# Neighbourhood attention: tiles of 8 rows by 16 columns of queries, with values regrouped through DRAM

## The edit

The queries and latent tokens are regrouped so that a unit holds 8 rows by 16 columns. Its latent keys are then 32 columns by 8 rows, 256 keys instead of 512. The mLSTM stage stores q in the order of blocks of 16 columns and k (and v, by a round trip through DRAM) in the order of columns; for that, its chunks in layer 0 are 512 and 256 columns wide instead of 384 and 384. The values of the latent tokens are written to DRAM in two transfers of 512 KB each, and the stage waits for them; the neighbourhood stage reads them back in seven transfers of 256 KB, one for each start of a group of 16 columns that is used. Biases become three tables of 128 x 256 for each head. The product with the gate in the close reads its result in the blocked order and writes it back in token order.

```diff
+        for order, first, spans in ((by_block, 8, CHUNKS[0:len(qchunks)]), (by_column, 12, CHUNKS)):
+            for i in range(2):
+                new = feature_parts(m, first // 2 + 14 + i, m.tiles[:, first + 2 * i:first + 2 + 2 * i], spans, by_act)
+                for p in new:
+                    p.hold = norm.done()
+                    if p.n == S:
+                        p.store = lambda act, x, out=p.out, order=order: act.activation(order(out), by_token(order, x), ACT.Copy,
+                                                                                        scale=UNSCALE)
+                parts += new
...
+        latent_value = parts[-3]
...
+        def values_out(sp):
+            by_col = m.columns.rearrange("(c t i) f -> i c t f", c=GRID, t=S // P)
+            yield latent_value.t1 + 1.5
+            sp.wait_ge(d.out["act"], latent_value.nth)
+            for i in range(2):
+                sp.dma_start(by_col[i], tokens(m, 1)[GRID * i:GRID * i + GRID, 0:S // P, :]).then_inc(written, 16)
+            yield d.end + 20.0
+            sp.wait_ge(written, 32)
...
+QCOLS, KCOLS = 16, 32
+ROWS = S // GRID
+KEY_COL = [min(max(QCOLS * b - QCOLS // 2, 0), GRID - KCOLS) for b in range(GRID // QCOLS)]
+BIAS_OF = (0, 1, 1, 2)
...
+def by_block(x):
+    return x.rearrange("p (b r c) -> p r b c", b=GRID // QCOLS, r=ROWS)
...
+def by_column(x):
+    return x.rearrange("p (c r) -> p r c", r=ROWS)
...
+    columns = {0: v[:, 0], 16: v[:, 1], 32: v[:, 2], 48: v[:, 3], 8: between[0], 24: between[1], 40: between[2]}
...
-        d = Dense(m, wt, parts, (6, 7), dsems, extra=10.0 + sum(4.3 if t < 4 else 1.6 for h, t in units))
-        weight = [1.0 if t < 4 else 0.45 for h, t in units]
+        d = Dense(m, wt, parts, (6, 7), dsems, extra=10.0 + sum(3.0 if t < 4 else 1.6 for h, t in units))
+        weight = [1.0 if t < 4 else 0.55 for h, t in units]
...
-        keys = lambda t: T if t < 4 else L
+        keys = lambda t: 2 * L if t < 4 else L
...
-                    pe.matmul(ps[:, 2, 0:L], qc[0], kc[0][:, S:T], start=True, stop=True, skip_group_check=True
-                              ).then_inc(first_half, 1)
-                    pe.matmul(ps[:, 1, :], qc[1], kc[1][:, 0:S], start=True, stop=True, skip_group_check=True)
-                    pe.matmul(ps[:, 0, :], qc[0], kc[0][:, 0:S], start=True, stop=True, skip_group_check=True)
-                    pe.wait_ge(first_half, halves_before[u] + 1)
-                    pe.matmul(ps[:, 2, L:2 * L], qc[1], kc[1][:, S:T], start=True, stop=True, skip_group_check=True
-                              ).then_inc(scored, 1)
...
+                spans = [(ROWS * KEY_COL[t], ROWS * KEY_COL[t] + L), (S, T)] if t < 4 else [(S, T)]
+                for i, (a, b) in enumerate(spans):
+                    for c in range(2):
+                        out = pe.matmul(ps[:, c, i * L:(i + 1) * L], qc[c], kc[c][:, a:b], start=True, stop=True,
+                                        skip_group_check=True)
+                out.then_inc(scored, 1)
...
-                    step(dve.scalar_tensor_tensor(e[:, :, 0:S], ps[:, 0:2, :], SCALE64, tables[h][:, :, j0:j0 + S],
+                    step(dve.scalar_tensor_tensor(e[:, :, 0:L], ps[:, 0:2, 0:L], SCALE64, tables[h][:, :, BIAS_OF[t], :],
...
-                    pe.wait_ge(copied, 2 * u + c)
+                    if u >= 1:
+                        pe.wait_ge(copied, 2 * u + c - 1)
                     for i in range(keys(t) // P):
-                        out = pe.transpose(ps[:, 3 + i // 4, (i % 4) * P:(i % 4 + 1) * P], W[c][:, i * P:(i + 1) * P],
-                                           m.ident[:, :])
+                        out = pe.transpose(ps[:, 3 + c, i * P:(i + 1) * P], W[c][:, i * P:(i + 1) * P], m.ident[:, :])
...
-                b0, nb = (0, 6) if t < 4 else (4, 2)
-                for i in range(nb):
+                blocks = [columns[KEY_COL[t] + QCOLS * j] for j in range(2)] if t < 4 else []
+                blocks += [v[:, 4], v[:, 5]]
+                if u == 0:
+                    pe.wait_ge(moved, 16 * len(columns))
+                for i, block in enumerate(blocks):
...
+        def shifts(sp):
+            yield -9.0
+            for first, block in columns.items():
+                sp.dma_start(block, m.columns[ROWS * first:ROWS * first + P]).then_inc(moved, 16)
...
-                dve.tensor_tensor(t2[:, h % 2, 0:ntok], y[:, h, 0:ntok], z[:, h, 0:ntok], ALU.mult).then_inc(multiplied, 1)
+                out = dve.tensor_tensor(by_token(by_block, t2[:, h % 2, 0:S]), by_block(y[:, h, 0:S]), by_token(by_block, z[:, h, 0:S]),
+                                        ALU.mult)
```

More of the change, by code:

```diff
@@ L1390, in mlstm_window @@
     z, o = m.tiles[:, 4:8], m.tiles[:, 28:32]
-    own = ("row0", "row1", "half", "th", "og")
+    own = ("row0", "row1", "half", "th", "og", "vout")
     with stage(nc, *(f"ml_{x}" for x in ATTENTION + DENSE + own), *(f"dn_{x}" for x in HEADNORM)) as (block, *sems):
@@ L1394, in mlstm_window @@
         asems, dsems, nsems = sems[:na], sems[na:na + nd], sems[na + nd + no:]
-        *rows_in, half_gated, tanh_done, out_gated = sems[na + nd:na + nd + no]
+        *rows_in, half_gated, tanh_done, out_gated, written = sems[na + nd:na + nd + no]
         def pre(dve, u, unit, step, a, reg):
@@ L1484, in broadcast @@
                 sp.dma_start(GB[h % 2], m.rows[h:h + 1, :].to_broadcast([P, 2 * T])).then_inc(rows_in[h % 2], 16)
+        def values_out(sp):
[6 more added lines that the diff above has]
+            sp.wait_ge(written, 32)
         @block.sync
         def _(sp):
-            weave(broadcast(sp), norm.selectors(sp), d.fetch(sp))
+            weave(broadcast(sp), norm.selectors(sp), d.fetch(sp), values_out(sp))
         @block.tensor
@@ L1504, in _, with by_token @@
             weave(a.pools(gp))
+QCOLS, KCOLS = 16, 32
+ROWS = S // GRID
+KEY_COL = [min(max(QCOLS * b - QCOLS // 2, 0), GRID - KCOLS) for b in range(GRID // QCOLS)]
+BIAS_OF = (0, 1, 1, 2)
+NBIAS = 3 * ROWS * KCOLS
+def by_block(x):
+    return x.rearrange("p (b r c) -> p r b c", b=GRID // QCOLS, r=ROWS)
+def by_column(x):
+    return x.rearrange("p (c r) -> p r c", r=ROWS)
+def by_token(order, x):
+    return x.rearrange("p (r b c) -> p r b c", r=ROWS, c=QCOLS) if order is by_block else x.rearrange("p (r c) -> p r c", r=ROWS)
 def neighbour_window(nc, m, l, wt, with_ctx):
@@ L1511, in neighbour_window @@
     ps = m.ps
-    E = [m.E[:, u, :].rearrange("p (c k) -> p c k", c=2) for u in range(2)]
+    E = [m.E[:, u, 0:4 * L].rearrange("p (c k) -> p c k", c=2) for u in range(2)]
     W, WT = (m.W, m.tiles[:, 20]), m.WT
@@ L1516, in neighbour_window @@
     nu = ntok // P
-    tables = [m.GB[:, 0:28 * GRID]] + [m.xa[:, i * 28 * GRID:(i + 1) * 28 * GRID] for i in range(3)]
-    tables = [b.rearrange("p (c x) -> p c x", c=2) for b in tables]
-    spare = m.xa[:, 3 * 28 * GRID:]
+    tables = [m.GB[:, 0:2 * NBIAS]] + [m.xa[:, i * 2 * NBIAS:(i + 1) * 2 * NBIAS] for i in range(3)]
+    tables = [b.rearrange("p (c n k) -> p c n k", c=2, n=3) for b in tables]
+    spare = m.xa[:, 6 * NBIAS:]
+    between = [spare[:, T:T + S]] + [m.E[:, u, 4 * L:4 * L + S] for u in range(2)]
+    columns = {0: v[:, 0], 16: v[:, 1], 32: v[:, 2], 48: v[:, 3], 8: between[0], 24: between[1], 40: between[2]}
     units = [(h, t) for h in range(KB) for t in range(nu)]
@@ L1523, in neighbour_window @@
     slots = [spare[:, 0:384], spare[:, 384:768]] if with_ctx else [spare[:, 0:S]]
-    names = DENSE + ("bias0", "bias1", "bias2", "bias3", "ms", "sc", "half", "st", "pre", "exp", "wa", "tr", "cp", "pv", "out")
+    names = DENSE + ("bias0", "bias1", "bias2", "bias3", "ms", "sc", "moved", "st", "pre", "exp", "wa", "tr", "cp", "pv", "out")
     with stage(nc, *(f"na_{x}" for x in names), *(f"mn_{x}" for x in HEADNORM)) as (block, *sems):
         dsems, biased, msteps = sems[0:3], sems[3:7], sems[7]
-        scored, first_half, steps, pre_done, exp_done, weighted, transposed, copied, valued, stored = sems[8:18]
+        scored, moved, steps, pre_done, exp_done, weighted, transposed, copied, valued, stored = sems[8:18]
         norm = HeadNorm(m, sems[18:], 2.0, m.tiles[:, 16:20], vec(m, "ml_g", l), m.tiles[:, 28:32], ntok,
@@ L1561, in scores @@
                 kc = [k[64 * c:64 * c + 64, h, :] for c in range(2)]
-                if t < 4:
-                    pe.matmul(ps[:, 2, 0:L], qc[0], kc[0][:, S:T], start=True, stop=True, skip_group_check=True
-                              ).then_inc(first_half, 1)
-                    pe.matmul(ps[:, 1, :], qc[1], kc[1][:, 0:S], start=True, stop=True, skip_group_check=True)
-                    pe.matmul(ps[:, 0, :], qc[0], kc[0][:, 0:S], start=True, stop=True, skip_group_check=True)
-                    pe.wait_ge(first_half, halves_before[u] + 1)
-                    pe.matmul(ps[:, 2, L:2 * L], qc[1], kc[1][:, S:T], start=True, stop=True, skip_group_check=True
-                              ).then_inc(scored, 1)
```

(49 more changed lines are left out.)

## What the kernel has to compute

```python
NA_KH_MAX = 8
NA_KW = 16
NA_QB = 16
NA_KBW = NA_QB + NA_KW
...
    kh = min(NA_KH_MAX, rows)
    ncb = GRID_W // NA_QB
    qcol = np.arange(GRID_W).reshape(ncb, NA_QB)
    kc0 = np.clip(np.arange(ncb) * NA_QB - NA_KW // 2, 0, GRID_W - NA_KBW)
    kcol = kc0[:, None] + np.arange(NA_KBW)[None, :]
    cs = np.clip(qcol - NA_KW // 2, 0, GRID_W - NA_KW)
    col_ok = (kcol[:, None, :] >= cs[:, :, None]) & (kcol[:, None, :] < cs[:, :, None] + NA_KW)
```

## Baseline

| what | value |
|---|---|
| time, median of 3 runs | 3273.53 us (3271.12 to 3280.67) |
| profiled execution: its own time / span | 3280.03 us / 3278.3 us |
| PE (TensorE) busy | 3121.2 us, 95% of the span |
| DVE (VectorE) busy | 1852.4 us, 57% |
| ACT (ScalarE) busy | 1291.0 us, 39% |
| HBM read, written | 260.93 MB, 4.24 MB: 81 GB/s over the span |

### One profiled run, no edit

How to read it: one execution, slowest core, us unless ns; L and a number is a source line. 1 busy time by engine, 2 the same in 40 slices (tenths; PEclk the granted TensorE clock), 3 DMA queues, 4 the chain that set the end, 5 groups by cost and what they waited for, 6 DMA issues and landing times. The chain is left out here.

```text
span 3278.3 us, 48150 instructions
## 1 busy us (share of the span) xinstructions
PE 3121.2 (95%) x19628; PEld 1883.8 (57%) x19628; DVE 1852.4 (57%) x3230; ACT 1291.0 (39%) x2383; POOL 96.1 (3%) x180
## 2 busy tenths in 40 slices
PE   7999989999999999999999998999999899999998
PEld 4576756756666556756656455455444656664444
DVE  6238668565634555768577466664333548853334
ACT  3234434344432324444445344343222327842322
POOL 0000002100000000001000000000000001100000
PEclk9999999999999999999999999999999999999999
DMA  7411111121122221121221332222223320022222
GB/s 307 155 53 40 40 63 62 58 66 39 47 91 82 83 79 66 40 76 68 66 81 62 116 129 78 77 91 92 101 92 113 115 91 1 2 92 101 103 93 88
DMA packets 50182, 270.49 MB, mean 83 GB/s; under 512 B 6277, under 2 KB 9989, under 8 KB 29357
## 3 DMA queue, kind: packets, MB, share of 16 engines
q1 hardware_dynamic: 49789, 267.29, 23.3%
q10 hardware_dynamic: 176, 0.13, 0.0%
HBM read 260.93 MB, written 4.24 MB: 81 GB/s over the span
## 5 line engine op out<-in xcount | busy, mean ns | idle before, releaser
L313 PE MATMUL banks<-h_sb,wsplit_sb 128*128 128x512 f16 (+2 forms) x8256 | 1574.9, 348 | 46.7 <-PEq L86 16.3
L313 PEld LDWEIGHTS banks<-h_sb,wsplit_sb 128*128 128x128 f16 x8256 | 801.6, 98 | 775.9 <-issue 95.5
L298 DVE SCALAR_TENSOR_TENSOR wsplit_sb<-ring_sb,wsplit_sb 128x1024 f16<-128x1024 f32 (+2 forms) x428 | 471.0, 1115 | 439.8 <-ACT wsplit_sb L288 437.1
L288 ACT ACTIVATE wsplit_sb<-ring_sb 128x1024 f16<-128x1024 f32 (+2 forms) x428 | 404.9, 962 | 624.1 <-PE banks L313 602.8
L313 PE MATMUL banks<-quads,wsplit_sb 128*128 128x512 f16 (+2 forms) x3300 | 590.3, 337 | 4.6 <-PEq L86 4.6
L313 PEld LDWEIGHTS banks<-quads,wsplit_sb 128*128 128x128 f16 x3300 | 321.8, 98 | 255.7 <-issue 11.6
L313 PE MATMUL banks<-wsplit_sb,h_sb 128*128 128x256 f16 x2112 | 240.4, 274 | 0.0
L313 PEld LDWEIGHTS banks<-wsplit_sb,h_sb 128*128 128x128 f16 x2112 | 207.3, 99 | 31.5 <-issue 6.0
L532 ACT ACTIVATE quads<-banks 128x256 f32<-128x256 f32 (+2 forms) x214 | 98.8, 464 | 304.5 <-PE banks L313 304.0
L619 PE MATMUL banks<-quads 64*128 64x256 f32 (+3 forms) x432 | 111.1, 501 | 20.9 <-DVE W_sb L1432 13.8
L1637 ACT ACTIVATE work_sb<-banks 128x768 f32<-128x768 f32 (+1 forms) x80 | 58.0, 725 | 173.6 <-PE banks L1648 133.0
(11 more groups left out here) (340 smaller groups left out, 3085.8 us busy)
## 6 DMA issues: line engine op xcount, KB each, us to landing
ring_sb<-in_w_in SPq DMA_DIRECT2D x52, 1024.0 KB, 4.8
ring_sb<-in_w_ffn SPq DMA_DIRECT2D x44, 1024.0 KB, 4.8
ring_sb<-in_w_merge SPq DMA_DIRECT2D x48, 768.0 KB, 4.4
ring_sb<-in_w_ffn SPq DMA_DIRECT2D x32, 704.0 KB, 4.1
quads<-in_w_mod SPq DMA_DIRECT2D x12, 1024.0 KB, 24.5
x_sb<-in_w_mod SPq DMA_DIRECT2D x12, 1024.0 KB, 7.5
ring_sb<-in_w_ab SPq DMA_DIRECT2D x12, 1024.0 KB, 5.0
ring_sb<-in_w_nsa SPq DMA_DIRECT2D x10, 1024.0 KB, 4.9
```

Of the source, the lines that this page charges most:

```text
L288: act.activation(m.wsplit[:, s, 0, half * n:half * n + n], m.ring[:, s, half * n:half * n + n], ACT.Copy, scale=WSCALE).then_inc(w.hi[s], 1)
L298: dve.scalar_tensor_tensor(m.wsplit[:, s, 1, half * n:half * n + n], m.ring[:, s, half * n:half * n + n], WSCALE, m.wsplit[:, s, 0, half * ...
L313: mm = pe.matmul(p.bank, *p.terms(k, pw, px), start=(p.opens and k == 0 and z == 0), stop=(p.closes and k == p.depth - 1 and z == 2))
```

## Expected

TensorE was taken to bound the kernel where the change acts. From 3273.5 us, 45 came off for 32 units and about 8 was added for the round trip: 3236.5, predicted as 3237 us, range 3222 to 3254.

## On the chip

Change in run time: -1.4%.

The changed kernel took 3229.73 us (median of 4 runs, 3228.34 to 3231.95) against 3274.31 us before: 44.6 us less, a ratio of 0.9863 with a 95% interval of 0.9848 to 0.9878. The profiled executions lie a little further apart: spans of 3230.2 and 3278.3 us, a difference of 48.1 us, as the profiled execution of before is 6 us above its median. The median of before is now that of four runs, 3274.31 us, instead of 3273.53.

What follows compares the result with a forecast made beforehand.

Steps and rivals of the forecast that it cites:

- The main cause: Where the change acts, TensorE is the bound, so what a unit takes off TensorE should come off the time.
- The unit: Neighbourhood stage: a latent unit costs about 4.5 us; a third goes, 1.4 us taken, so 32 units give 45 us.
- The second set of transposes: In a latent unit before: six transposes at 0.80 us, like the first set; both sets go from 1.60 to about 1.07.
- They should not become the limit: VectorE and ScalarE, whose tiles shrink with the keys, should not become the limit; no size given.
- The round trip: Latent values through DRAM: write wait adds 2 to 4 us a layer, seven reads 1 to 2; about 8 together.
- the exposure: End of the mLSTM stage: the stage waits for the write beyond 5.5 us of token products, 2 to 4 us a layer.
- the landing of a weight load: A megabyte takes 4.8 us for a weight load; the scattered write of latent values may take twice that.
- The rival: 2.8 MB a layer of extra traffic exposed at 81 GB/s: 70 us in all, about 3298 us; chance of slower 0.04.

## Afterwards

### Why the prediction was right, and which terms were off

The forecast was 3237 us (3222 to 3254), faster; measured were 3229.73 us. The main cause is the one it named: TensorE is the limit of both neighbourhood stages, and about 30% less work for it per latent unit comes off the time. With TensorE's work alone cut in the kernel before (512 keys scored, four transposes and four value blocks for each head, softmax still on 768) the two stages lost 41.4 us and the kernel 36.9 us; with the softmax work alone cut to 512 keys they lost 9.6 us, and the kernel 4.2.

**The unit.** The forecast put a unit at about 4.5 us, took a third off, 1.5 us, and counted 1.4 because something is fixed. The trace has 4.42 us before and 3.12 after: 1.30 us, 41.6 us for 32 units against the 45 forecast. Two sizes were off. The second set of transposes before was taken at the 0.80 us of the first, but the timeline shows 0.66. And scores (1.49 to 1.07), transposes (1.46 to 1.02) and values (1.47 to 1.03) fell by 28 to 30% and not by a third, so that 0.17 us of a unit stayed and not 0.1. That the two stages lost 41.4 us with this part alone cut is a closer match than it deserves: in layer 0 TensorE's busy time fell by 24.0 us, 3 us more than its 16 units account for, and its idle time rose by 1.2, and the 36.9 us by the medians are known to about 5 us.

**VectorE and ScalarE.** "They should not become the limit" held in layer 1: cutting the softmax work alone changed that stage by 0.8 us. What was missed is that in layer 0 they were in the way already: TensorE waited 5.0 us for tanh evictions that stood behind softmax work on ScalarE, and 0.7 us once that work was shorter. With the softmax work alone cut that stage lost 8.8 us in the traces, half of it idle time and half of it a clock that no longer fell. The second half may be chance: with TensorE's part alone cut, the same waits stood there (5.6 us) and the granted clock was 1.00, against 0.99 in the kernel before. With the whole change the two stages gave 54.4 us in the traces, not 45.

**The round trip.** Forecast were 3 to 6 us a layer for it, about 8 in all; with write, wait and reads taken out the kernel took 3231.77 us, no less than with them. The step that failed is the exposure. The forecast doubled the landing of a weight load, 4.8 us, for the scattered write, and so had it outlast the 5.5 us of token products behind it; at 4.8 us its own figures would have hidden it. The writes landed 5.1 us after their issue while the two token products ran, and the stage's barrier opened at most 0.4 us later for them (TensorE idle 1.00 us instead of 0.64 in layer 0, 0.90 in both in layer 1).

**Chunks.** A cost of the same size was there, but elsewhere, and the forecast has no term for it. The chunks of 512 and 256 columns in the mLSTM stage of layer 0 made that stage 4.0 us longer in the profile of the change, and 5.9 us longer than with the old chunks and stores put back, which alone brought the kernel to 3224.35 us. With the chunks kept and only the stores put back to token order the kernel took 3231.79 us, the stage 226.7 us, and TensorE still waited 14.0 us for the weighted scores; with both put back 10.1.

The 4.0 us understate it. In the first 34 us of the stage the granted clock was 0.95 in three traces, that of before among them, and 1.00 in the other four, which is worth 1.9 us; both occur with either widths. From the first matmuls of the stage's scores (458.74 us in the changed kernel's trace) to its end the four traces with the old widths take 184.4 to 184.6 us and the three with the new ones 190.4 to 192.4: 6 to 8 us for the widths. By the medians it is 5.4 us, or 7.4 when the kernel with only its stores put back is the one compared. In layer 1, where the chunks of k have the new widths too, the stage took 174.7 us, against 174.2 with the old ones put back: no such cost.

The timeline shows one new wait in the stage of layer 0, in the row of the changed kernel (an older one grew from 1.64 to 2.05 us):
```profile
576.46 2.93 PE L619 MATMUL banks<-quads 128*128 128x512 f32 x4 [3.49 <-DVE W_sb L1432]
```
With the old chunks the same four matmuls start without a wait and take half as long:
```profile
570.97 1.45 PE L619 MATMUL banks<-quads 128*128 128x512 f32 x4
```
In the 20 us around it (566 to 586) the granted clock is 0.91 with the wait and 1.00 without: after 3.49 us idle the matmuls ran at the lower of the two levels. The wait alone does not settle the clock: after a later one of 2.27 us four such matmuls took 1.56 us in the changed kernel's trace, and after the same wait 2.00 to 2.93 in the other six. The Trainium skill, page "TensorE: Matmul & The Clock Gate", section "Part 1: The HAM clock gate", says that the throttled clock is the default and activity releases it, with the two levels 1.2 and 2.4 GHz; the trace agrees on the two levels, 2.93 against 1.45 us.

**The rest.** That the total came within 7.3 us of the forecast is in part luck, as the errors offset: 8 us too many for the round trip and about 4 to 9 us of waits and clock in layer 0 not foreseen, against 5 to 8 us of chunks not foreseen and 3 us too much for the units. The rival, 70 us of exposed traffic at the page's mean rate, did not occur: the reads of layer 0 were all issued by 654.7 us and landed within 6.2, the first value product ran at 702.2, and the writes run beside matmuls. What stays open is a few us: by the medians the two parts alone give 41.1 us, while the change without its chunk cost gives 49.0, each known to 6 us or so. In the traces the two parts alone give 51.0 of the 54.4 us. Part of the difference is in layer 1, where the cut of TensorE alone left it waiting 2.4 us for weighted scores. The new plan of times in the neighbourhood stage, which only the whole change has, was in no run by itself. Why the wider chunk delays the weighted scores in the mLSTM stage was not tried either; the order of work that is planned for each engine differs between the two.

### What to carry to other kernels

Where the windows show TensorE busy for the whole of a stretch, the start-to-start times of a unit on it are a good price: 1.30 us a unit read from two timelines, 41.6 us for 32, against 36.9 us by the medians, known to about 5, and 41.4 in the traces. Before pricing a transfer, look at what still runs between its issue and the wait for it; 1 MB written in 5 us while 5 to 6 us of matmuls ran cost nothing that showed. And price the side conditions of a new layout too: the widths of the chunks, changed only so that a store could be reordered, gave back 5.4 us or more, not far from the 8 that the whole round trip was feared to cost.

### What was not expected of the hardware

A store of ScalarE from PSUM of 128 x 512 float32 takes 1.11 us where consecutive elements land 32 bytes apart (k, by columns), and 0.60 us where runs of 16 elements stay together (q, by blocks), as much as in token order in the run with the stores put back. The timeline of ScalarE after:
```profile
538.08 0.60 ACT L1448 ACTIVATE quads<-banks 128x512 f32<-128x512 f32 x1 [2.44 <-PE banks L313]
550.30 1.11 ACT L1448 ACTIVATE quads<-banks 128x512 f32<-128x512 f32 x1 [0.94 <-PE banks L313]
```
Here it cost nothing, as the run with stores in token order was not faster.
